# A two-block transformer kernel: block 1's residual held with features on partitions, and three feed-forward layers wholly in columns

## The chip, the cores and the metric

The kernel is one program on one core of a Trainium2 chip. The metric is the device time of one execution in microseconds. A core has TensorE (the profile's PE, its weight loads PEld), VectorE (DVE), ScalarE (ACT), GpSimd (POOL) and SyncE (SP), which here issues nearly all loads.

## What is computed

One sequence of 256 tokens with 1024 features goes through two blocks. All is float32. The parts that matter here:

```python
def rms_norm(x, g):
    y = xf * lax.rsqrt(jnp.mean(xf * xf, axis=-1, keepdims=True) + EPS)
    return (y * g).astype(x.dtype)
def swiglu_ffn(x, g, w_gate, w_up, w_down):      # 1024 -> 2816 -> 1024
    h = rms_norm(x, g)
    return (jax.nn.silu(h @ w_gate) * (h @ w_up)) @ w_down
# block 1
x = x + 0.5 * swiglu_ffn(x, ffn1_norm, ...)
h = rms_norm(x, mix_norm)
(aq, ak, av, iq, ik, iw, mx, mv, mi, mf, mo, ga, gb) = split_columns(h @ w_in)
ya = dsa_attention(...); yb = mlstm_branch(...)
merged = sigmoid(ga) * (ya @ w_proj_a) + sigmoid(gb) * (yb @ w_proj_b)
x = x + merged @ w_out
x = x + 0.5 * swiglu_ffn(x, ffn2_norm, ...)
# block 2: feed-forward with a norm before and after it, a mixer,
# cross attention to 256 memory rows, and a last feed-forward
```

## The kernel before

**Products.** Each product is made three times in a rounded format: a float32 operand is split into `hi` (rounded) and `lo` (the rest), and a product is hi·hi + lo·hi + hi·lo, all three added up in PSUM. The weights stream through once in 376 *units* of about 128x1024 values (512 KB): SP loads unit u into `stage[u % 6]`, ACT rounds it into `w_hi[u % 7]` (L1038), DVE subtracts to get `w_lo` (L1440), PE multiplies (L453) and signals `s.used`. `hi_to(n)` and `lo_to(n)` in the ACT and DVE programs are the places, written out by hand, where these two engines make the next weight parts, up to unit n; whatever stands behind such a call or behind a wait is queued.

**Forms.** In `rows` form the activations are the stationary operand and 512 weight columns stream: 12 matmuls a unit, tokens on the partitions of the result. In `cols` form the weights are stationary and 256 tokens stream: 24 matmuls a unit, features on the partitions of the result. Both stream 6,144 columns for a unit.

**Stages.** FFN 0, mixer 1 (`M1`), FFN 1, FFN 2, mixer 2 (`M2`), cross attention, FFN 3. An FFN is six blocks of 512 features (the last has 256), each four gate and then four up units, and then the down product, 22 units from `DOWN[n]`. Block 0 is in rows form and so is the down product; blocks 1 to 5 are in cols form. The result of block 0 (`act_rows`) is therefore turned by eight transposes after the second down unit.

**The residual** `m.x` has tokens on partitions. After each stage DVE adds the product (`add`, L1559), ACT squares with an accumulator, DVE and POOL make the inverse root (one number a token, a partition's scalar), DVE writes the normed rows to `xr` (`normed`, L1466), PE turns them (`norm_turn`, eight transposes for each of the two halves of tokens), ACT and DVE split the result into `h_hi` and `h_lo`. To hide this, the last six units before a norm (`tail`) and the first units behind it (`head`) are run in halves of tokens. In FFN 0 a longer variant works on the first block un-normed (`first_hi`, `first_lo`, `first_head`), and the normed activations are made for blocks 1 to 5 (`first_normed`).

**PSUM** is four pairs of banks; `free[pair]` names the semaphore that PE waits for before it writes a pair again. In FFN 0 to 2 gate uses pair 1 and up pair 0.

**Mixer 1** weaves the attention's, the index's and the mLSTM's small matmuls between its 55 units; PE waits at named semaphores there, among them `qkT` (ACT's copy of the turned queries, L1223), `mtd` (DVE's copy of a turned weight tile, L1835), `ybl` and `apt`. Results of the units leave PSUM through `evac` on ACT, with the sigmoid for `ga`, `gb` and `mo`.

## Time and profile before

| | us |
|---|---|
| median of three runs | 1120.12 |
| lowest, highest | 1116.64, 1124.43 |
| the profiled execution: its span, first to last instruction | 1114.4 |
| PE busy in it | 1104.9 (99%) |
| DVE busy | 720.3 (65%) |
| ACT busy | 562.5 (50%) |
| granted TensorE clock, mean | 0.999 |

The profile gives the profiled execution no other time than its span; the median of the runs is 5.7 us longer than that. A busy PE says little by itself, since matmuls overlap: what a unit costs is read from the distance of matmul starts in the timeline.

### The profile page before, as it was taken

How to read it: one execution, taken by the hardware profiler on the slowest of the kernel's cores; microseconds unless marked ns; L12 is line 12 of the kernel's file. 1: busy time of each engine (PE TensorE's matmuls, PEld its weight loads, DVE VectorE, ACT ScalarE, POOL GpSimd, SP SyncE). 2: the span in 40 equal slices, each digit the busy share in tenths (PEclk: the TensorE clock that was granted, in tenths of full speed). 3: DMA queues.
4: the chain of work that ended last, by engine and by line, in shares of the span. 5: the costliest groups of instructions: out<-in, count | busy, mean ns of one | idle time of the engine just before them, and what ended most of it. 6: DMA issues, size and time to landing. Idle time of an engine off the chain costs nothing.

```text
span 1114.4 us, 17847 instructions
## 1 busy us (share of the span) xinstructions
PE 1104.9 (99%) x7560; PEld 1007.3 (90%) x7560; DVE 720.3 (65%) x833; ACT 562.5 (50%) x743; POOL 51.3 (5%) x63
## 2 busy tenths in 40 slices
PE   8999999999999999999999999999999999999998
PEld 6999988988999899998889998889988987999986
DVE  7865644788967666664475666555868657666652
ACT  7554443467664454444444545445746446444441
POOL 0000000300000000000020000010201001000000
PEclk9999999999999999999999999999999999999999
DMA  8857655754465576666487576539355635766641
GB/s 279 295 176 212 193 175 137 224 164 135 126 197 165 176 247 188 203 183 201 133 287 222 156 245 187 187 119 346 114 170 175 204 114 179 237 188 191 199 141 38
DMA packets 112607, 209.19 MB, mean 188 GB/s; under 512 B 8848, under 2 KB 18192, under 8 KB 112400
## 3 DMA queue, kind: packets, MB, share of 16 engines
q1 hardware_dynamic: 109728, 198.53, 56.9%
q0 software_dynamic: 2512, 9.44, 2.6%
q8 instruction: 59, 0.97, 0.3%
q14 instruction: 20, 0.16, 0.0%
q10 hardware_dynamic: 288, 0.08, 0.0%
HBM read 206.98 MB, written 1.05 MB: 187 GB/s over the span
## 4 chain that ended last, share of the span: by engine, by line
PE 96%; DVE 2%; issue 1%; ACT 0%; DMA 0%; POOL 0%; DVEq 0%; POOLq 0%; ACTq 0%
PE pair L453 93%; PE pair L457 3%; DVE w_lo L1440 1%; DMA ident<-in_consts 0%; DVE xr L1466 0%; DVE x L1579 0%; DVE h_lo L1499 0%; POOL stat L2088 0%; ACT xr L1050 0%; ACT r_hi L1062 0%; DVE r_lo L1477 0%; POOL post_stat L2092 0%; ACT xr L1044 0%; DVEq L2181 0%; DVE y L1571 0%
## 5 line engine op out<-in xcount | busy, mean ns | idle before, releaser
L1440 DVE TENSOR_TENSOR w_lo<-stage,w_hi 128x1024 fp32r<-128x1024 f32 (+2 forms) x376 | 455.7, 1227 | 214.2 <-ACT w_hi L1038 212.1
L1038 ACT CAST w_hi<-stage 128x1024 fp32r<-128x1024 f32 (+2 forms) x376 | 387.2, 1045 | 290.2 <-PE pair L453 279.9
L453 PE MATMUL pair<-h_hi,w_hi 128*128 128x256 f32 x1504 | 418.2, 278 | 0.0
L453 PE MATMUL pair<-h_hi,w_lo 128*128 128x256 f32 x1504 | 416.0, 277 | 0.0
L453 PE MATMUL pair<-h_lo,w_hi 128*128 128x256 f32 x1504 | 415.9, 277 | 0.0
L453 PEld LDWEIGHTS pair<-h_hi,w_hi 128*128 128x128 f32 x1504 | 282.5, 188 | 4.3 <-issue 3.1
L453 PEld LDWEIGHTS pair<-h_hi,w_lo 128*128 128x128 f32 x1504 | 282.7, 188 | 0.0
L453 PEld LDWEIGHTS pair<-h_lo,w_hi 128*128 128x128 f32 x1504 | 282.4, 188 | 0.2
L453 PE MATMUL pair<-w_hi,f_hi 128*128 128x512 f32 x352 | 137.7, 391 | 0.0
L453 PE MATMUL pair<-w_lo,f_hi 128*128 128x512 f32 x352 | 137.1, 389 | 0.0
L453 PE MATMUL pair<-w_hi,f_lo 128*128 128x512 f32 x352 | 137.0, 389 | 0.0
L453 PE MATMUL pair<-w_hi,h_hi 128*128 128x512 f32 (+1 forms) x272 | 106.5, 392 | 0.5 <-DVE w_lo L1440 0.5
L453 PE MATMUL pair<-w_lo,h_hi 128*128 128x512 f32 (+1 forms) x272 | 105.5, 388 | 0.0
L453 PE MATMUL pair<-w_hi,h_lo 128*128 128x512 f32 (+1 forms) x272 | 105.3, 387 | 0.0
L453 PEld LDWEIGHTS pair<-w_lo,f_hi 128*128 128x128 f32 x352 | 66.1, 188 | 13.7
L453 PEld LDWEIGHTS pair<-w_hi,f_lo 128*128 128x128 f32 x352 | 66.1, 188 | 13.3
L453 PEld LDWEIGHTS pair<-w_hi,f_hi 128*128 128x128 f32 x352 | 66.1, 188 | 13.3
L1506 DVE TENSOR_TENSOR act_buf<-act_buf,pair 128x1024 f32<-128x1024 f32 (+1 forms) x40 | 44.6, 1115 | 32.5 <-ACT act_buf L1097 22.8
L453 PEld LDWEIGHTS pair<-w_hi,h_hi 128*128 128x128 f32 x272 | 51.1, 188 | 11.3 <-DVE w_lo L1440 0.7
L453 PEld LDWEIGHTS pair<-w_lo,h_hi 128*128 128x128 f32 x272 | 51.1, 188 | 10.5
L453 PEld LDWEIGHTS pair<-w_hi,h_lo 128*128 128x128 f32 x272 | 51.2, 188 | 10.0
L1108 ACT CAST f_hi<-act_buf 128x1024 fp32r<-128x1024 f32 (+1 forms) x20 | 19.3, 966 | 57.8 <-DVE act_buf L1506 57.8
(289 smaller groups left out, 941.4 us busy)
## 6 DMA issues: line engine op xcount, KB each, us to landing
stage<-in_ffn_w_up SPq DMA_DIRECT2D x88, 512.0 KB, 4.4
stage<-in_ffn_w_down SPq DMA_DIRECT2D x88, 512.0 KB, 3.9
stage<-in_ffn_w_gate SPq DMA_DIRECT2D x87, 512.0 KB, 4.4
stage<-in_w_in SPq DMA_DIRECT2D x52, 512.0 KB, 4.2
stage<-in_w_out SPq DMA_DIRECT2D x16, 512.0 KB, 4.0
stage<-in_xa_wkv SPq DMA_DIRECT2D x16, 512.0 KB, 5.0
stage<-in_xa_wq SPq DMA_DIRECT2D x8, 512.0 KB, 4.5
stage<-in_xa_wo SPq DMA_DIRECT2D x8, 512.0 KB, 5.6
```

What stands on the lines that cost most here:

```text
L453: return e.matmul(o, l, r, start=start, stop=stop, skip_group_check=True)
L457: return e.transpose(o, i_, m.ident[0:n, 0:n])
L1038: e.copy(m.w_hi[u % PLACES][:, 0:w], m.stage[u % STAGES][:, 0:w]).then_inc(s.hi, 1)
L1108: e.copy(flat(m.f_hi[n][:, 4 * b:4 * b + w // S, :]), buf).then_inc(s.fhi, 1)
L1440: e.tensor_tensor(m.w_lo[slot][:, 0:w], m.stage[u % STAGES][:, 0:w], m.w_hi[slot][:, 0:w].bitcast(F32), ALU.subtract).then_inc(s.lo, 1)
L1506: return e.tensor_tensor(buf, buf, src, ALU.mult)
```

## The change

`m.x` becomes `m.xT`, features on partitions, until FFN 2's down product. The input comes transposed (`xT`, one 128x256 tile for each 128 features). For the norms 0 to 3:

- ACT and DVE split gain times residual, without the inverse root, straight into `h_hi` and `h_lo` (`scaled_hi`, `scaled_lo`, one 128x256 tile each). No transposes.
- ACT squares the residual, DVE adds the squares up (`fold`), and PE sums over features by a product with a matrix of 1/1024 (`mean_squares`, one 256-column matmul and two of one column), which gives the mean square once along the free dimension and once on partitions.
- DVE adds epsilon (`variances`), ACT takes the square root, DVE the reciprocal and a Newton step of three operations (`inverse_roots`): 258 values on every partition, `rB`.
- The results of products are then multiplied by `rB`: in the FFNs the gate result on DVE before the sigmoid (`s.gr`, which frees the gate pair) and the down result in `update` (FFN 2: in the post norm) (up itself is not multiplied, so its factor is applied to the down result); in mixer 1 by ACT's scale where tokens are on partitions (`rows_evac`) and otherwise by six DVE operations (`by_rank`), after which ACT takes the sigmoid from SBUF.

FFN 0 to 2 have block 0 in cols form too, and FFN 0 and 1 the down product; so has mixer 1 its last product, `w_out`. FFN 2's down product stays in rows form, its order of chunks is now the natural one, and behind its second unit 16 transposes bring the residual back to tokens on partitions. `tail` and `head` are gone from norms 1 to 3: the units behind such a norm wait for `s.ulo`, two chunks of features at a time.

```diff
-                form = "rows" if n0 == 0 else "cols"
+                form = "rows" if n == 3 and n0 == 0 else "cols"
...
-                b = Block("rows", 512, 4, 4, m.f_hi[n], m.f_lo[n], pairs[2 + half])
-                for k in DOWN_ORDER:
+                last_first = n == 3
+                b = Block("cols" if n < 2 else "rows", 512, 4 if last_first else 0, 4 if last_first else FC, m.f_hi[n], m.f_lo[n], pairs[2 + half])
+                for k in DOWN_ORDER if last_first else range(0, FC, 2):
...
-        in_halves(d["w_out"], 0, (2, 3))
+        in_halves(d["w_out"], 0, (2, 3), "cols")
...
+    e.dma_start(m.xT[:, 0:1, :], d["xT"][:, 0:1, :]).then_inc(s.xin0, 16)
     load(0)
-    load(1)
-    e.dma_start(m.x[:, 1, left], d["x"][P:2 * P, left]).then_inc(s.x1_left, 16)
-    load(2)
-    load(3)
-    e.dma_start(m.x[:, 0, right], d["x"][0:P, right]).then_inc(s.x0_right, 16)
-    e.dma_start(m.x[:, 1, right], d["x"][P:2 * P, right]).then_inc(s.x1_right, 16)
+    e.dma_start(m.xT[:, 1:4, :], d["xT"][:, 1:4, :]).then_inc(s.xin1, 16)
+    for u in range(1, 4):
+        load(u)
+    e.dma_start(m.xT[:, 4:8, :], d["xT"][:, 4:8, :]).then_inc(s.xin2, 16)
...
+    def scaled_unit(u, i):
+
+        e.wait_ge(s.ulo, 8 * i + plan.units[u].k1)
+        unit(u)
+
+    def mean_squares(i):
+
         ps = take(2)
-        e.wait_ge(s.rt, 2)
+        e.wait_ge(s.one, 2)
+        e.wait_ge(s.ssum, i + 1)
+        mm(ps[:, 0:S], m.all_over_d[:], m.ssum, True, False)
         for t in range(T):
-            ins = mm(ps[:, t * P:(t + 1) * P], m.stat[:, t, 3:4].to_broadcast([P, P]), m.ident[:], t == 0, t == 1)
-        ins.then_inc(s.rb, 1)
-        free[2] = (s.xr, 4)
-        e.wait_ge(s.rlo, first_at(1, 1) + 2)
-        for u in range(5, 8):
-            unit(u)
+            ins = mm(ps[:, S + t:S + t + 1], m.ssum[:, t * P:(t + 1) * P], m.all_over_d[:, 0:1], False, t == 1)
+        ins.then_inc(s.stp, 1)
+        free[2] = (s.var, i + 1)
...
+    def ffn_by_columns(n, i, gate, up, d0, d1):
         F, DN = plan.F[n], plan.DOWN[n]
-        if i:
-            head(F, 7, i, 5, t1)
+        if n == 0:
+            first_unit()
+        at = 5 if n == 0 else 3
+        for j in range(8):
+            scaled_unit(F + j, i)
+            if j == at:
+                mean_squares(i)
+        free[gate], free[up] = (s.gr, 6 * n + 1), (s.prod, 6 * n + 1)
+        for b in range(1, 6):
+            nu = 4 if b < 5 else 2
+            for j in range(nu):
+                unit(F + 8 * b + j)
+            free[gate] = (s.gr, 6 * n + b + 1)
+            for j in range(nu):
+                unit(F + 8 * b + nu + j)
+            free[up] = (s.prod, 6 * n + b + 1)
+        for j in range(11):
+            if j % 2 == 0:
+                e.wait_ge(s.flo, 6 * n + j // 2 + 1)
+            unit(DN + j)
+            if n == 2 and j == 1:
+                for t, pair in enumerate((up, gate)):
+                    ps = take(pair)
+                    for k in range(DC):
+                        ins = turn(ps[:, k * P:(k + 1) * P], m.xT[:, k, t * P:(t + 1) * P])
+                    ins.then_inc(s.xbk, 1)
+                    free[pair] = (s.xrow, t + 1)
+            if n == 2 and j in (5, 7):
+                norm_turn(4, (j - 5) // 2, (gate, up)[(j - 5) // 2])
+        if n < 2:
+            for j in range(11, 22):
+                unit(DN + j)
+            free[d0], free[d1] = (s.xT, 8 * n + 2), (s.xT, 8 * n + 4)
         else:
-            first_head()
+            for j in range(11, 16):
+                unit(DN + j)
+            tail(DN + 16, (5,), 5, 1, 0)
...
+    def scaled_hi(i, k):
+
+        if i:
+            e.wait_ge(s.xT, 4 * (i - 1) + k // 2 + 1)
+        else:
+            e.wait_ge((s.xin0, s.xin1, s.xin1, s.xin1, s.xin2, s.xin2, s.xin2, s.xin2)[k], 16)
+        e.activation(m.h_hi[:, k, :], m.xT[:, k, :], ACT.Copy, scale=m.col(PRE_NORMS[i], k)).then_inc(s.uhi, 1)
+
+    def squares(i, p):
+
+        e.activation(m.sqT[:, 512 * p:512 * p + 512], flat(m.xT[:, 2 * p:2 * p + 2, :]), ACT.Square).then_inc(s.sqT, 1)
+
+    def new_norm(i, half):
+
+        for k in range(4 * half, 4 * half + 4):
+            scaled_hi(i, k)
+        for p in range(2 * half, 2 * half + 2):
+            squares(i, p)
+
+    def std_deviations(i):
+
+        e.wait_ge(s.var, i + 1)
+        e.activation(m.std, m.var, ACT.Sqrt).then_inc(s.std, 1)
+
+    def rows_evac(u_last, pair, out, func=ACT.Copy, nw=512):
+
+        e.wait_ge(s.rB, 2)
+        e.wait_ge(s.used, u_last + 1)
+        for t in range(T):
+            ins = e.activation(out[:, t, 0:nw], m.pair[pair][:, t * 512:t * 512 + nw], func, scale=m.rB[1][:, S + t:S + t + 1])
+        ins.then_inc(s.ev, 1)
...
+    def ffn_by_columns(n):
+        F = plan.F[n]
+        for b in range(6):
+            nu = 4 if b < 5 else 2
+            w = FF_BLOCKS[b][1] // P * S
+            buf = m.act_buf[n][b % 2][:, 0:w]
+            if b == 0:
+                hi_to(F + 8)
+                std_deviations((0, 2, 3)[n])
+            hi_to(F + 8 * b + gate_units(n, b) + 5)
+            e.wait_ge(s.silu, 6 * n + b)
+            e.wait_ge(s.gr, 6 * n + b + 1)
+            e.activation(m.act_rows[n][:, 0:w], buf, ACT.Sigmoid).then_inc(s.sig, 1)
+            hi_to(F + 8 * b + 2 * nu + 5)
+            e.wait_ge(s.prod, 6 * n + b + 1)
+            e.copy(flat(m.f_hi[n][:, 4 * b:4 * b + w // S, :]), buf).then_inc(s.fhi, 1)
...
+        def gate_sigmoid(n, g):
+            e.wait_ge(s.dev, 3 + n)
+            e.activation(g, g, ACT.Sigmoid).then_inc(s.ev, 1)
+
+        hi_to(U + 8)
+        std_deviations(1)
         hi_to(U + 9)
-        evac(U + 3, 1, flat(m.q_raw[:]))
+        rows_evac(U + 3, 1, m.q_raw)
...
-        evac(U + 14, 0, m.xpad[:, :, 3:3 + S], view=lambda ps: ps[:, :].rearrange("p (c s) -> p c s", c=4))
-
         e.wait_ge(s.zero, 1)
-        e.wait_ge(s.ev, 4)
+        e.wait_ge(s.dev, 2)
...
-            if j == 0:
-                evac(U + 34, 1, flat(m.gb[:, 0:4, :]), ACT.Sigmoid)
+            if j:
+                gate_sigmoid(j - 1, flat((m.ga, m.ga, m.gb)[j - 1][:, (0, 4, 0)[j - 1]:(4, 8, 4)[j - 1], :]))
             hi_to(U + min(42 + j, 44))
         att_out(0, 2, flat(m.ya_hi[:]))
-        evac(U + 38, 0, flat(m.gb[:, 4:8, :]), ACT.Sigmoid)
+        gate_sigmoid(3, flat(m.gb[:, 4:8, :]))
...
+    scaled_hi(0, 0)
+    hi_to(1, 0)
+    for k in range(1, 4):
+        scaled_hi(0, k)
     hi_to(4, 0)
-    e.wait_ge(s.x0_left, 16)
-    square(m.x, 0, 0)
+    squares(0, 0)
     hi_to(5, 0)
-    e.wait_ge(s.x1_left, 16)
-    square(m.x, 1, 0)
-    e.wait_ge(s.x0_right, 16)
-    square(m.x, 0, 1)
-    e.wait_ge(s.x1_right, 16)
-    square(m.x, 1, 1)
-    first_hi(0, 1, [0, 1])
-    hi_to(6, 0)
-    first_hi(1, 1, [0, 1])
+    squares(0, 1)
+    new_norm(0, 1)
     hi_to(9, 0)
-    for j in range(4):
-        first_norm_hi(j)
-    ffn(0, 0, 1, 0, 2, 3)
-    add_ffn_tail(0, 0, 1, 0)
+    ffn_by_columns(0)
+    by_columns_tail(0, 1)
...
+    def scaled_lo(i, k):
+
+        e.wait_ge(s.uhi, 8 * i + k + 1)
+        e.scalar_tensor_tensor(m.h_lo[:, k, :], m.xT[:, k, :], m.col(PRE_NORMS[i], k), m.h_hi[:, k, :].bitcast(F32),
+                               ALU.mult, ALU.subtract).then_inc(s.ulo, 1)
+
+    def fold(i, p):
+
+        all_, one = m.sqT[:, 0:512], m.sqT[:, 512 * p:512 * p + 512]
+        e.wait_ge(s.sqT, 4 * i + p + 1)
+        if p > 1:
+            e.wait_ge(s.fold, 3 * i + p - 1)
+        e.tensor_tensor(all_, all_, one, ALU.add).then_inc(s.fold, 1)
+        if p == 3:
+            e.wait_ge(s.fold, 3 * i + 3)
+            e.tensor_tensor(m.ssum, m.sqT[:, 0:S], m.sqT[:, S:2 * S], ALU.add).then_inc(s.ssum, 1)
+
+    def variances(i):
+
+        e.wait_ge(s.stp, i + 1)
+        e.tensor_scalar(m.var, m.pair[2][:, 0:S + T], EPS, None, ALU.add).then_inc(s.var, 1)
+
+    def inverse_roots(i):
+
+        r = m.rB[i][:]
+        e.wait_ge(s.std, i + 1)
+        link(e.reciprocal(r, m.std))
+        linked()
+        link(e.tensor_tensor(m.std, r, r, ALU.mult))
+        linked()
+        link(e.scalar_tensor_tensor(m.std, m.std, -0.5, m.var, ALU.mult, ALU.mult))
+        linked()
+        e.scalar_tensor_tensor(r, m.std, 1.5, r, ALU.add, ALU.mult).then_inc(s.rB, 1)
+        e.wait_ge(s.rB, i + 1)
+
+    def update(stage, i, p, pair, weight, buf=None):
+
+        xv, src = flat(m.xT[:, 2 * p:2 * p + 2, :]), m.pair[pair][:, 512 * (p % 2):512 * (p % 2) + 512]
+        if buf is None:
+            e.scalar_tensor_tensor(xv, src, weight, xv, ALU.mult, ALU.add).then_inc(s.xT, 1)
+            return
+        tmp = buf[:, 512 * (p % 2):512 * (p % 2) + 512]
+        link(e.scalar_tensor_tensor(tmp.rearrange("p (c s) -> p c s", c=2), src.rearrange("p (c s) -> p c s", c=2), weight,
+                                    bcast(m.rB[i][:, 0:S], 1, 2), ALU.mult, ALU.mult))
+        linked()
+        e.tensor_tensor(xv, xv, tmp, ALU.add).then_inc(s.xT, 1)
...
+    def by_columns_tail(n, i):
+        DN, E = plan.DOWN[n], plan.DOWN[n] + 22
+        own = (0, 2)[n]
+        lo_to(DN + 16)
+        for half in range(2):
+            e.wait_ge(s.used, DN + 11 * half + 11)
+            for p in (2 * half, 2 * half + 1):
+                update(2 * n, own, p, 2 + half, 0.5, m.act_buf[n][half])
+            for k in range(4 * half, 4 * half + 4):
+                scaled_lo(i, k)
+            if half == 0:
+                fold(i, 1)
+                lo_to(E + 3)
+        fold(i, 2)
+        fold(i, 3)
+        lo_to(E + 5)
...
+    def ffn_by_columns(n, i, gate, up):
         F = plan.F[n]
-        if i:
-            norm_lo(i, 1, t1)
+        for b in range(6):
+            nu = 4 if b < 5 else 2
+            w = FF_BLOCKS[b][1] // P * S
+            k = 4 * b
+            buf = m.act_buf[n][b % 2][:, 0:w]
+            last = F + 8 * b + gate_units(n, b) - 1
+            if b == 0:
+                lo_to(F + (8 if n == 0 else 7))
+                variances(i)
+                lo_to(F + (9 if n == 0 else 8))
+                inverse_roots(i)
+            if n or b:
+                lo_to(last + 6)
+            e.wait_ge(s.used, last + 1)
+            e.tensor_tensor(buf.rearrange("p (c s) -> p c s", s=S), m.pair[gate][:, 0:w].rearrange("p (c s) -> p c s", s=S),
+                            bcast(m.rB[i][:, 0:S], 1, w // S), ALU.mult).then_inc(s.gr, 1)
+            last = F + 8 * b + 2 * nu - 1
+            lo_to(last + 6)
+            e.wait_ge(s.sig, 6 * n + b + 1)
+            e.tensor_tensor(buf, buf, m.act_rows[n][:, 0:w], ALU.mult).then_inc(s.silu, 1)
+            e.wait_ge(s.silu, 6 * n + b + 1)
+            e.wait_ge(s.used, last + 1)
+            e.tensor_tensor(buf, buf, m.pair[up][:, 0:w], ALU.mult).then_inc(s.prod, 1)
+            f_hi, f_lo = m.f_hi[n][:, k:k + w // S, :], m.f_lo[n][:, k:k + w // S, :]
+            e.wait_ge(s.fhi, 6 * n + b + 1)
+            e.tensor_tensor(flat(f_lo), buf, flat(f_hi).bitcast(F32), ALU.subtract).then_inc(s.flo, 1)
...
+        def by_rank(n, u_last, pair, out):
+            e.wait_ge(s.used, u_last + 1)
+            e.tensor_tensor(out, m.pair[pair][:, :].rearrange("p (c s) -> p c s", s=S), bcast(m.rB[1][:, 0:S], 1, 4), ALU.mult).then_inc(s.dev, 1)
+
+        lo_to(U + 7)
+        variances(1)
+        lo_to(U + 8)
+        inverse_roots(1)
...
         lo_to(U + 15)
+        by_rank(0, U + 10, 1, m.iqT[:])
         e.wait_ge(s.ikt, 1)
...
         pick(0, 4)
+        by_rank(1, U + 14, 0, m.xpad[:, :, 3:3 + S])
         lo_to(U + 19)
...
         e.reciprocal(m.den[:], m.den[:]).then_inc(s.rden, 1)
+        by_rank(2, U + 26, 1, m.ga[:, 0:4, :])
         for pr in range(2):
...
+        by_rank(3, U + 30, 0, m.ga[:, 4:8, :])
         att_mask(0, 1, 1, 2, m.sc_a, masks(1))
```

## Rows read from the trace of the kernel before

**Rows 1.** The page, engines: busy us, share, instructions; then the chain by engine.
```profile
PE 1104.9 (99%) x7560; PEld 1007.3 (90%) x7560; DVE 720.3 (65%) x833; ACT 562.5 (50%) x743; POOL 51.3 (5%) x63
...
PE 96%; DVE 2%; issue 1%; ACT 0%; DMA 0%; POOL 0%; DVEq 0%; POOLq 0%; ACTq 0%
```

**Rows 2.** Timeline of PE: start us, us, engine, line, operation. One rows unit.
```profile
149.71 0.39 PE L453 MATMUL pair<-w_hi,f_lo 128*128 128x512 f32 x1
...
151.97 0.39 PE L453 MATMUL pair<-w_lo,f_hi 128*128 128x512 f32 x1
```

**Rows 3.** Timeline of PE, cols form, 24 matmuls apart: mixer 1, then mixer 2.
```profile
299.90 0.28 PE L453 MATMUL pair<-h_hi,w_hi 128*128 128x256 f32 x1
...
302.62 0.28 PE L453 MATMUL pair<-h_hi,w_hi 128*128 128x256 f32 x1
...
764.63 0.28 PE L453 MATMUL pair<-h_hi,w_hi 128*128 128x256 f32 x1
...
767.45 0.28 PE L453 MATMUL pair<-h_hi,w_hi 128*128 128x256 f32 x1
```

**Rows 4.** The chain in order of time: start us, us, what; norm 2.
```profile
371.17 0.87 PE pair L457 x8
372.05 11.00 PE pair L453 x48
383.05 0.87 PE pair L457 x8
```

**Rows 5.** Timeline of PE at norm 1, second half of tokens.
```profile
198.40 1.23 PE L457 MATMUL pair<-ident,xr 128*128 128x128 f32 x8 [0.20 <-DVE xr L1466]
```

**Rows 6.** Timeline of PE: full float32 matmuls of 256 columns.
```profile
815.20 1.89 PE L453 MATMUL pair<-xr,pw 128*128 128x256 f32 x8
```

**Rows 7.** Timeline of DVE: reciprocals of 8 and of 4 columns.
```profile
286.28 0.20 DVE L1641 RECIPROCAL tot_a<-tot_a 128x8 f32<-128x8 f32 x1
...
308.24 0.17 DVE L1641 RECIPROCAL tot_a<-tot_a 128x4 f32<-128x4 f32 x1
```

**Rows 8.** Timeline of ACT around a change of its function table.
```profile
301.80 1.05 ACT L1038 CAST w_hi<-stage 128x1024 fp32r<-128x1024 f32 x1 [2.04 <-PE pair L453]
302.87 1.28 ACT L1167 ACT_TABLE_LOAD   x1
304.16 0.51 ACT L1167 ACTIVATE big<-big,nmax_a 128x256 f32<-128x256 f32 x1
```

**Rows 9.** Timeline of mixer 1: DVE, ACT and PE around `qkT`.
```profile
242.57 1.22 DVE L1440 TENSOR_TENSOR w_lo<-stage,w_hi 128x1024 fp32r<-128x1024 f32 x1
...
241.86 2.08 ACT L1220 ACTIVATE xr<-xpad,par 128x256 f32<-128x256 f32 x4
...
244.79 1.10 ACT L1223 ACTIVATE qT<-pair,par 128x1024 f32<-128x1024 f32 x1
...
246.95 0.38 PE L457 MATMUL pair<-ident,q_nrm 128*128 128x128 f32 x2
```

**Rows 10.** Timeline of mixer 1: DVE's copy and the PE matmuls that read it.
```profile
287.97 0.51 DVE L1835 COPY wt<-pair 128x384 f32<-128x384 f32 x1
...
288.62 1.58 PE L453 MATMUL pair<-mv,wt 128*128 128x128 f32 x12
```

**Rows 11.** Timeline of the first 46 us: PE at block 1's first matmul; DVE.
```profile
32.92 0.28 PE L453 MATMUL pair<-h_hi,w_hi 128*128 128x256 f32 x1
...
38.28 1.40 DVE L1509 SCALAR_TENSOR_TENSOR act_rows<-pair,stat,act_rows 128x512 f32<-128x512 f32 x2
```

**Rows 12.** The page, costliest groups: busy us, mean ns of one, idle before.
```profile
L1440 DVE TENSOR_TENSOR w_lo<-stage,w_hi 128x1024 fp32r<-128x1024 f32 (+2 forms) x376 | 455.7, 1227 | 214.2 <-ACT w_hi L1038 212.1
L1038 ACT CAST w_hi<-stage 128x1024 fp32r<-128x1024 f32 (+2 forms) x376 | 387.2, 1045 | 290.2 <-PE pair L453 279.9
```

**Rows 13.** Groups of DVE by form: 256-column operations with a partition's scalar.
```profile
L1754 DVE SCALAR_TENSOR_TENSOR xr<-xpad,par,xr 128x256 f32<-128x256 f32 x12 | 5.6, 484 | 0.3
```

**Rows 14.** DMA in the first 20 us, by half microsecond.
```profile
GB/s 0 0 0 42 143 190 348 366 365 337 344 279 311 377 406 389 373 340 299 303 352 406 414 414 401 401 410 397 381 389 385 393 385 393 389 381 377 393 365 348
```

507 lines of the change are left out of this document (192 added, 315 removed).

## The prediction

> **What bounds the kernel now.** I read the engines and the chain first. PE is busy for 99% of the span, and the chain that ended last runs 96% of its length over PE [rows 1]. DVE (65%) and ACT (50%) are far from full, so what they gain or lose counts only where PE waits for them. A busy PE proves nothing yet, so next comes the timeline of PE. Between the two matmuls of 512 columns shown lie ten intervals in 151.97 - 149.71 = 2.26 us, so 0.2267 us each and 2.72 us for a unit of 12 [rows 2]. 24 matmuls of 256 columns take 302.62 - 299.90 = 2.72 us [rows 3]. The 376 units alone are so 1,023 of the 1,114 us, and the rest is small matmuls, transposes and the start. The change streams exactly as many unit columns as before. It can win only what stands between units, and lose only where PE comes to wait.
>
> **Rows to columns: nothing.** 76 units change form: block 0 of three FFNs (8 units' worth each, 24), two down products (44) and `w_out` (8). Each costs 2.72 us in either form [rows 2, 3], so the sum is 0. Bounds: with a cost c for every weight load, 512a + c = 0.2267 and 256a + c = 0.1133 give c = 0.000. The upper bound is the pace of a stretch of mixer 2, where 24 matmuls took 767.45 - 764.63 = 2.82 us [rows 3] in the same form at the same granted clock; 76 x 0.10 = 8 us if the changed units ran so. I take 0, since the three FFNs' own column units are of the first kind.
> A rule speaks against this edit. The Trainium skill (TensorE: Matmul & The Clock Gate, Back-to-back issue gap) says that the spacing is set by the weight load and the matmul together, 81 ns at 128 columns and 131 ns at 512. A straight line between them gives, as an estimate from that page, 98 ns at 256: 2.35 us against 1.57 us a unit, and 59 us more for 76 units. The trace does not agree, as the two rows above are equal to a hundredth.
>
> **Transposes removed: -9.0 us.** Nine groups of eight transposes go: three of `act_rows`, two for each of norms 1 to 3, 0.87 us each [rows 4], 7.8 us. The four units in halves between them cost 11.00 us against 48 x 0.2267 = 10.88 [rows 4], so entering and leaving such a group costs up to 0.1 us more; I take 0.07, 0.7 us for nine. Norm 1 also had a real wait: its second group took 1.23 instead of 0.87 us and began 0.20 us late [rows 5], 0.5 us. Sum 9.0, bounds 8.3 and 9.7. The DVE, ACT and POOL chain behind these groups goes too, but PE did not wait for it elsewhere.
>
> **Matmuls added: +3.7 us.** The 16 transposes in FFN 2's down product are two groups of the size above, 1.9 us. `mean_squares` is one full float32 matmul of 256 columns, 1.89 / 8 = 0.24 us [rows 6], and two of one column, between nothing and the same 0.24 each. I take 0.6 us with the entry, bounds 0.3 and 0.8. Three of the four stand in a full PE queue: 1.8 us. The fourth is in the head, below.
>
> **Norms 1 to 3, PE's new wait for `ulo`.** The units behind the norm need chunks 0 to 3 of the features first, which come from the half product finished 11 units earlier (norm 2: two units earlier). Chunks 4 and 5 are wanted two units behind the end, 5.44 us. DVE's way there is two `update`s of two 512-column operations at 0.70 [rows 11], 2.8 us, or one each at norm 2, where two weight parts of 1.13 may stand ahead instead, and then two `scaled_lo` of 0.48 [rows 13]: 3.8 us, and some 4.1 with ACT's tiles. Slack 1.3 us and more: 0. `lo_to` has let PE have four more units by then, so the queued weight parts do not matter.
>
> **The root's chain.** From the end of `mean_squares` to a free gate pair: `variances` 0.5, square root 0.5, the reciprocal, three operations of 0.48 = 1.45 [rows 13], the gate product 1.13 to 1.23 [rows 12], and up to two weight parts on DVE. A reciprocal of 258 columns is not in the trace. Those of 8 and 4 columns took 0.20 and 0.17 us [rows 7], 7.5 ns a column; times 258, and the 0.14 that is left, 2.1 us. The lower bound is an ordinary 256-column operation, 0.48; the upper 2.3. Sum 5.7, with weight parts 8. In FFN 1 and 2 PE wants the pair four units, 10.9 us, later; in mixer 1, where ACT takes the place of DVE with two operations of 0.65, after the three narrow units, 8.3 us, and there the sum is 7.0. Both are hidden, the second by 1.3 us only. Every FFN changes ACT's function table twice. The load took 1.28 us, 0.02 us behind a cast, and the next activation began at once [rows 8], and no PE wait follows from it since the load can go ahead of the wait. The Trainium skill (ScalarE: Activation LUTs, What ACT_TABLE_LOAD costs) adds 1.38 us of drain to every switch; by that the head's stall below would be 1.4 us longer. The trace shows no such gap.
>
> **The head: +0.6 us.** Before, block 1's first matmul was at 32.92 us [rows 11]. Now PE begins earlier, without a transpose, but the weights come no faster: DMA moves 0.15 to 0.2 MB a half microsecond from 3 us on [rows 14], and the 3.2 MB of input and five units are in by about 12.5 us, as before (the slices up to there add up to 3.6 MB, which has the small tables and a part of the next unit in it). The smaller first tile and `params` ahead of `ident` on ACT's queue only bring the first unit forward; `ident` is first wanted in mixer 1. From there on I follow ACT: weight part 4 until 13.5, a square 0.65, four tiles of 0.5, two squares, then casts at 0.95 [rows 12]; unit 6's is done at 19.2. DVE: a `fold` that waits for the second square stands ahead of weight part 4, then four tiles, part 5 at 19.4, two folds and a sum, part 6 at 22.3. PE starts unit 6 there, 25.0, `mean_squares` 25.6, units 7 and 8 until 31.1. The root's chain ends at 33.5: here DVE's part 10 must come before the root, ACT's cast 10 stands behind the square root, and that costs 2.1 us in series. PE waits 2.4 us for the gate pair and starts block 1 at 33.5. Bounds: with the short reciprocal and no wait 31.1 (-1.8); with a later fold, or a slower start of PE at half clock, 36 (+3).
>
> **Mixer 1: +2.7 us.** Six `by_rank` of 1.2 us are added to DVE and six evacuations leave ACT, four of which come back as sigmoids. PE has two thin places.
> - `xpad`: ACT began the four taps at 241.86 itself. Now they wait for `by_rank(1)`, which stands behind the picks where a weight part began at 242.57, so it ends at 243.8. The taps, a cast and `qT` follow, and `qT` ends not at 245.89 but at 247.9, where PE wanted it at 246.95 [rows 9]. +1.1 us.
> - `mtd`: DVE's copy ended at 288.48, and PE's matmuls that read it began at 288.62, straight behind the unit before [rows 10]. `by_rank(2)` is put ahead of that copy: +1.2 us. What then is late shifts with PE.
> Two further waits (`ybl` and the last `apt`) I put at 0.4 us together. The lower bound of all is 0 if DVE has idle time ahead of both, the upper 6 if the other by_ranks are also exposed.
>
> **Sum.** -9.0 + 3.7 + 0.6 + 2.7 = -2.0 us: a span of 1112.4 us, and against the median of 1120.1, which is 5.7 us over the profiled span, 1118.1 us. Of what else moves nothing is on the path: POOL loses three gain loads and six small roots and is busy for 5% [rows 1], and the memory rows' gain is loaded earlier. A measurement here tells 1% (11 us) from no change.
>
> **Rivals.**
> - *Bigger gain.* DVE has room ahead of its three thin places and the reciprocal is cheap: head -1.8 and mixer 0 in place of 0.6 and 2.7, -7.1 us, 1113. For it: DVE is idle for 214 us ahead of the weight parts [rows 12]. Against: in mixer 1 the two rows of PE and DVE touch [rows 10]. 0.17. Over 1%, 11 us, would need an idle PE that the chain doesn't show: 0.05 more.
> - *Slower: doubled weight loads.* Place: the 76 units. Each now has 24 loads, and if they run at mixer 2's pace the price is 8 us, so 1126. It decides from 2.0 / 76 = 0.026 us a unit. By the page's rule above it would be 59 us more, 1177. For: the 2.82 us [rows 3]. Against: 2.72 in the same form elsewhere. 0.09, of which 0.01 for the page's.
> - *Slower: DVE as the bound in mixer 1.* With 7.3 us more work the look-ahead of weight parts is used up after 290 us, PE waits for `w_lo`, and with the two stalls the mixer loses some 8 instead of 2.7 us: 1123. It decides when DVE's look-ahead of weight parts is spent, whose depth there the calls of `lo_to` put at two to five units, 5 to 14 us; the price is my estimate from the 7.3 us less what idle time takes up. 0.12.
> - *The moves are not hidden at the norms:* PE waits 2 us at each of three, +6: 1124. 0.08.
>
> **Chances.** Forecast 0.49 (1115 to 1121 by the bounds of its terms), bigger gain 0.22, the three slower ones 0.29. Over 1% faster only a part of the second: 0.05; over 1% slower, the loads' page rule, two slower rivals at once or a head that stands: 0.08; within 1% 0.87. The range 1111 to 1127 leaves out a tenth on either side.
>
> **What would show it.** Right: column units of FFN 0's down product at 0.113 us a matmul; no transposes at norms 1 to 3; in the waits of PE some 2.4 us for `act_buf` at 31 us, 1 us each near `qT` and `wt` in mixer 1; `RECIPROCAL` of 258 columns at 2 us. Wrong: PE waits on `h_lo` or `w_lo` behind a norm, a clock under 1.00 behind the head's stall, or a pace of 0.118 us in the changed units.

## The result: 1132.5 us, slower by 1.2%, and where it went

The changed kernel took 1132.47 us (median of 4 runs, 1130.61 to 1132.61), the kernel before, on the same chip, 1118.47. The ratio is 1.0123, 95% interval 1.0096 to 1.0150. Forecast were 1118.1 us, within 1% with 0.87; over 1% slower had 0.08. The profiled span is 1130.6 us against 1114.4, 16.2 us more, at the same granted clock (0.999).

First the page of the changed kernel, lines that answer to [rows 1, 12].
```profile
PE 1116.8 (99%) x8418; PEld 1056.3 (93%) x8418; DVE 756.0 (67%) x864; ACT 564.4 (50%) x738; POOL 45.2 (4%) x52
...
L1465 DVE TENSOR_TENSOR w_lo<-stage,w_hi 128x1024 fp32r<-128x1024 f32 (+2 forms) x376 | 452.1, 1226 | 221.0 <-ACT w_hi L1056 219.9
L1056 ACT CAST w_hi<-stage 128x1024 fp32r<-128x1024 f32 (+2 forms) x376 | 381.9, 1043 | 242.4 <-PE pair L455 230.3
```
PE is 11.9 us busier, though it streams no more unit columns; DVE and ACT still have over 220 us of idle time ahead of the weight parts. So most of the loss is no wait. PE's waits are the ones that were forecast, and they are small (line waited for: us in total, times, longest).
```profile
PE pair L455 <- DVE act_buf L1583: 1.7, 1, 1.7
...
PE pair L455 <- DVE w_lo L1465: 1.4, 2, 0.9
...
PE pair L455 <- DVE wt L1903: 1.0, 1, 1.0
PE pair L459 <- ACT qT L1261: 0.9, 1, 0.9
```
What is left is the pace. The timeline of PE, two rows 24 matmuls of 256 columns apart in each case: the down product of layer 0; layer 1 ahead of the norm's matmuls, these themselves, and behind them; layer 3, whose code is unchanged.
```profile
145.49 0.28 PE L455 MATMUL pair<-f_lo,w_hi 128*128 128x256 f32 x1
...
148.37 0.28 PE L455 MATMUL pair<-f_lo,w_hi 128*128 128x256 f32 x1
...
382.53 0.28 PE L455 MATMUL pair<-h_hi,w_hi 128*128 128x256 f32 x1
...
385.25 0.28 PE L455 MATMUL pair<-h_hi,w_hi 128*128 128x256 f32 x1
...
388.65 0.59 PE L455 MATMUL pair<-xr,all_over_d 128*128 128x256 f32 x2
389.08 0.50 PE L455 MATMUL pair<-all_over_d,xr 128*128 128x1 f32 x4
...
400.13 0.28 PE L455 MATMUL pair<-h_hi,w_hi 128*128 128x256 f32 x1
...
402.96 0.28 PE L455 MATMUL pair<-h_hi,w_hi 128*128 128x256 f32 x1
...
981.52 0.28 PE L455 MATMUL pair<-h_hi,w_hi 128*128 128x256 f32 x1
...
984.35 0.28 PE L455 MATMUL pair<-h_hi,w_hi 128*128 128x256 f32 x1
```
The lines show three paces of the same instruction: 2.72, 2.83 and 2.88 us for 24, or 113.3, 117.8 and 120.0 ns each, with nothing between them to wait for. Each holds through whole stages. The account of the 16.2 us, with the paces read from the ends of all 376 units (us a unit, before and after; the last column is units times the difference):

| stage | units | before | after | us |
|---|---|---|---|---|
| down products, layers 0 and 1 | 44 | 2.72 | 2.88 | +7.0 |
| layer 1 behind the norm | 39 | 2.72 | 2.83 | +4.2 |
| layer 2 behind the norm | 39 | 2.72 | 2.83 | +4.2 |
| layer 3, columns blocks | 36 | 2.72 | 2.83 | +3.8 |
| mixer 2, columns products with `h` | 12 | 2.83 | 2.72 | -1.3 |
| everything else | | | | -1.7 |

The forecast for everything else was -2.0.

### The profile page after: what moved, and what is told of

Read it like the earlier page. It is cut to its first block, busy times and chain, and to the rows that moved or that the text cites. A ratio compares the mean times of both kernels' runs of the same rounds, so it can differ in the third digit from the quotient of the medians.

```text
span 1130.6 us, 19589 instructions
## 1 busy us (share of the span) xinstructions
PE 1116.8 (99%) x8418; PEld 1056.3 (93%) x8418; DVE 756.0 (67%) x864; ACT 564.4 (50%) x738; POOL 45.2 (4%) x52
## 4 chain that ended last, share of the span: by engine, by line
PE 93%; DVE 4%; issue 1%; ACT 1%; DMA 0%; POOL 0%; SPq 0%; DVEq 0%; POOLq 0%; ACTq 0%
PE pair L455 91%; PE pair L459 2%; DVE w_lo L1465 1%; DMA x<-in_xT 0%; DVE work L1809 0%; DVE x L1657 0%; DVE xr L1491 0%; DVE top L1807 0%; DVE work L1792 0%; ACT w_hi L1056 0%; DVE dm L1838 0%; DVE dm L1778 0%; DVE den L1843 0%; DVE r_low L1519 0%; ACT xr L1071 0%
## 5 line engine op out<-in xcount | busy, mean ns | idle before, releaser
L455 PE MATMUL pair<-h_hi,w_hi 128*128 128x256 f32 x1760 | 493.9, 281 | 4.1 <-DVE act_buf L1583 1.7
L455 PE MATMUL pair<-h_lo,w_hi 128*128 128x256 f32 x1760 | 490.9, 279 | 0.0
L455 PE MATMUL pair<-h_hi,w_lo 128*128 128x256 f32 x1760 | 490.9, 279 | 0.0
L455 PE MATMUL pair<-f_hi,w_hi 128*128 128x256 f32 x352 | 99.6, 283 | 0.0
L455 PE MATMUL pair<-f_hi,w_lo 128*128 128x256 f32 x352 | 99.6, 283 | 0.0
L455 PE MATMUL pair<-f_lo,w_hi 128*128 128x256 f32 x352 | 99.6, 283 | 0.0
L455 PE MATMUL pair<-w_hi,f_hi 128*128 128x512 f32 x176 | 68.9, 392 | 0.0
L455 PE MATMUL pair<-w_lo,f_hi 128*128 128x512 f32 x176 | 68.6, 390 | 0.0
L455 PE MATMUL pair<-w_hi,f_lo 128*128 128x512 f32 x176 | 68.5, 389 | 0.0
L455 PEld LDWEIGHTS pair<-f_hi,w_hi 128*128 128x128 f32 x352 | 67.6, 192 | 0.0
```

What stands on the lines that cost most here:

```text
L455: return e.matmul(o, l, r, start=start, stop=stop, skip_group_check=True)
```

## Experiments

"Pace" is always the median time of a unit of 24 matmuls in a stage. "After" is the changed kernel, and each edit is to it unless said.

**1 and 2. How much of it is chance?** Both kernels once more, unchanged. 

> The unchanged kernel before, once more with a profile. Theory A (a pace per stage that an execution falls into): the stages in columns form run at 2.72 or 2.83 us a unit, and not in the same stages as in the first profile (there all at 2.72 but the start of mixer 2 at 2.83); the span moves by about 4 us for each feed-forward layer that is slow. Rival B (the pace belongs to the program): the same stages at the same pace, mixer 2 at 2.83, all else at 2.72, span within 1 us of 1114.

> The unchanged changed kernel, once more with a profile. Theory A: the down products of the first two layers again at 2.88 us a unit, but the 2.83 of layers 1, 2 and 3 may be 2.72 in some of them. Rival B: 2.88 and 2.83 in the same stages as in its first profile, span within 1 us of 1130.6.

Measured: before 1117.94 us, after 1130.56 us. Down products 2.88 and layers 1 and 2 at 2.83 again; but layer 3 was now at 2.72 and mixer 2 at 2.83 in the second run of after, and mixer 2 at 2.72 in the one of before. Layer 3 of after, second profile:
```profile
982.02 0.28 PE L455 MATMUL pair<-h_hi,w_hi 128*128 128x256 f32 x1
...
984.74 0.28 PE L455 MATMUL pair<-h_hi,w_hi 128*128 128x256 f32 x1
```
So two of the table's lines are drawn anew in each execution (mixer 2 and layer 3, 1.3 and 3.8 us), and three belong to the change, 15.4 us.

**3. Where the moving tile stands.** The kernel sets where a tile begins in a partition by the remainder of its address on 512 bytes: 448 for the weights, 128 for `h` (`H_REST`), 448 for `f` (`F_REST`), the activations that the down product reads. In the columns form `f` is the moving operand and a weight tile the stationary one.
```diff
-            self.f_hi.append(sb(f"f_hi{n}", [P, FC, S], F32R, F_REST))
-            self.f_lo.append(sb(f"f_lo{n}", [P, FC, S], F32R, F_REST))
+            rest = H_REST if n < 2 else F_REST
+            self.f_hi.append(sb(f"f_hi{n}", [P, FC, S], F32R, rest))
+            self.f_lo.append(sb(f"f_lo{n}", [P, FC, S], F32R, rest))
```


> The changed kernel with the activations f_hi and f_lo of layers 0 and 1 placed at byte 128 of 512 instead of 448 in each partition, where h_hi and h_lo stand, away from the 448 of the weight tiles. Theory (placement): stationary and moving operand with the same remainder collide in columns form; the 44 units of the two down products go from 2.88 to 2.72 us, 7 us less. Rival (the columns form itself is slower with 11 pairs of chunks in one accumulation, or with these tiles): 2.88 stays and the time stays at the changed kernel's, ratio 1.012.

Measured: 1129.47 us, ratio 1.0089 (1.0060 to 1.0117). This interval and that of the change, 1.0096 to 1.0150, overlap, so the time alone does not settle it; the trace does. Layer 0's down product is at 2.72; layer 1's at 2.83, the pace its gate and up units came in with:
```profile
146.16 0.28 PE L456 MATMUL pair<-f_hi,w_hi 128*128 128x256 f32 x1
...
148.88 0.28 PE L456 MATMUL pair<-f_hi,w_hi 128*128 128x256 f32 x1
...
517.56 0.28 PE L456 MATMUL pair<-f_hi,w_hi 128*128 128x256 f32 x1
...
520.39 0.28 PE L456 MATMUL pair<-f_hi,w_hi 128*128 128x256 f32 x1
```
The 2.88 goes with the tile's place. And the middle pace, once entered, is carried from stage to stage: here through layer 1's down product and into layer 2 (the four units ahead of its norm at 2.83, which in after are at 2.72).

**4. A short stop.**
```diff
             if j == at:
                 mean_squares(i)
+                if i > 1:
+                    e.wait_ge(s.var, i + 1)
```


> The changed kernel in which TensorE waits behind the mean squares of norms 2 and 3 until VectorE has read them (about 0.8 us each). Theory (a slow pace begins behind those small matmuls and lasts until TensorE next stands still, as it did at unit 9 of layer 0): layers 1 and 2 run at 2.72 us a unit from there instead of 2.83, 2 x 39 x 0.107 = 8.3 us less, 1.6 us more for the waits, net 6.7 us less. Rival (the pace is the stage's or the execution's, whatever stands ahead): 2.83 stays in both and the time is 1.6 us longer.

Measured: 1130.04 us (1.0066 to 1.0153). The wait made the unit 0.7 us longer and changed nothing else, both layers at 2.83.

**5 and 6. The one-column matmuls.** In 5 (first diff) they are left out for norms 0 and 2, whose values nobody reads; in 6 (second) they go first.
```diff
-        mm(ps[:, 0:S], m.all_over_d[:], m.ssum, True, False)
-        for t in range(T):
+        ins = mm(ps[:, 0:S], m.all_over_d[:], m.ssum, True, i in (0, 2))
+        for t in range(T if i in (1, 3) else 0):
```
```diff
-        mm(ps[:, 0:S], m.all_over_d[:], m.ssum, True, False)
         for t in range(T):
-            ins = mm(ps[:, S + t:S + t + 1], m.ssum[:, t * P:(t + 1) * P], m.all_over_d[:, 0:1], False, t == 1)
+            mm(ps[:, S + t:S + t + 1], m.ssum[:, t * P:(t + 1) * P], m.all_over_d[:, 0:1], t == 0, False)
+        ins = mm(ps[:, 0:S], m.all_over_d[:], m.ssum, False, True)
```


> The kernel after the change, with the two one-column matmuls of mean_squares left out for norms 0 and 2 (their roots are then made over 256 columns instead of 258); for norms 1 and 3 they stay. Norm 0's row roots and norm 2's are read by nobody, so nothing else changes. In the three profiles so far of this code (after, after again, f at remainder 128) every unit of 24 matmuls behind mean_squares(2) and mean_squares(3) took 2.83 us instead of 2.72, and PE went on so to the end of the 39 units of that stage. Theory A (the one-column matmuls shift TensorE's weight loads against its matmuls, and the shift stays): feed-forward layer 1 (behind norm 2) runs at 2.72 and layer 2 (behind norm 3) stays at 2.83, so that the profile holds its own control; 39 x 0.107 = 4.2 us less, about 1126.5. Theory B (the 256-column matmul in full float32 does it, or a short stop of PE): both layers stay at 2.83 and the time at about 1130.5 less 0.1. Theory C (the pace is drawn anew in each execution and has nothing to do with mean_squares): layers 1 and 2 differ from earlier profiles without order.

> The kernel after the change, with the order in mean_squares turned round: the two one-column matmuls first, the 256-column one last. Nothing is left out. Theory A (what follows the one-column matmuls directly decides): both layers 1 and 2 run at 2.72, 78 x 0.107 = 8.3 us less, about 1122. Theory B (the full-float32 matmul puts PE into the slower pace wherever it stands): both stay at 2.83, about 1130.5. If only one of the layers changes, neither holds and the pace depends on the arrival time as well.

Measured: 1132.48 and 1131.84 us, ratios 1.0154 (1.0122 to 1.0185) and 1.0134 (1.0108 to 1.0160). Layers 1 and 2 at 2.83 in both: theory A fell twice. In the norm's place the 256-column float32 matmul alone is enough (run 9 has another float32 one, with other tiles, that is not). In run 5 layer 0 was at 2.83 too, from its stop at unit 9 on, where in after and in run 6 it was at 2.72; so that stage is drawn as well, 3.8 us.

**7. A long stop.** As 4, for the whole root.
```diff
+                    e.wait_ge(s.rB, i + 1)
```


> The kernel after the change, where PE waits behind mean_squares(2) and (3) until the DVE has made the whole root (s.rB), some 4 to 5 us, not the 0.7 us of the run that waited for the mean squares alone. In layer 0 PE stood 2.0 us at unit 9 of its own and ran at 2.72 from there. Theory A (a standstill of about 2 us or more ends the slower pace): layers 1 and 2 run at 2.72 behind the wait, 76 x 0.107 = 8.1 us saved against some 9 us of waiting, so 1129 to 1133. Theory B (a standstill does not end it, something else at unit 9 did): 2.83 stays, about 1139.

Measured: 1141.41 us. PE stood still for 4.72 us in each layer, as expected (4 to 5). But the units took 10.59 and 10.70 us beside 3.70, some 7 us more, since the granted clock was 0.50 for 6.8 us in each, from within the stop until some 4.5 us behind it. Layer 1: PE's first matmul behind the stop, and the stretch at half clock (us, busy times of PE, PEld, DVE, ACT and POOL, granted clock, DMA share, GB/s):
```profile
395.94 0.58 PE L455 MATMUL pair<-h_hi,w_hi 128*128 128x256 f32 x1 [4.72 <-DVE r_low L1527]
...
393.60:400.30 6.70, 4.36 (x20) 4.37 (x21) 4.54 (x6) 1.94 (x2) 0.00 (x0) 0.50 0.60 195
```
Behind it, with the clock back at 1.00, layer 1 came out at 2.72, layer 2 at 2.83:
```profile
408.35 0.28 PE L455 MATMUL pair<-h_hi,w_hi 128*128 128x256 f32 x1
...
411.07 0.28 PE L455 MATMUL pair<-h_hi,w_hi 128*128 128x256 f32 x1
...
611.09 0.28 PE L455 MATMUL pair<-h_lo,w_hi 128*128 128x256 f32 x1
...
613.92 0.28 PE L455 MATMUL pair<-h_lo,w_hi 128*128 128x256 f32 x1
```
So such a stop, with the clock's fall, doesn't reliably mend the pace. One run can't say more; that the pace is drawn anew there fits layer 0, where behind the stop of 1.7 to 2.1 us at unit 9 the pace was 2.72 in eight profiles and 2.83 in three (runs 5, 11 and 12).

**8 and 18. The place, turned round.** h at 448 (the diff), then h and, for layers 0 and 1, f at 192.
```diff
+X_REST = 448
...
-        self.h_hi = sb("h_hi", [P, DC, S], F32R, H_REST)
-        self.h_lo = sb("h_lo", [P, DC, S], F32R, H_REST)
+        self.h_hi = sb("h_hi", [P, DC, S], F32R, X_REST)
+        self.h_lo = sb("h_lo", [P, DC, S], F32R, X_REST)
```


> The kernel after the change, with h_hi and h_lo, the moving operands of the gate, up and mixer-in products, placed at remainder 448 of 512 bytes, where the weight tiles and f stand, instead of 128; f stays at 448. Theory A (a columns unit whose moving tile stands at the weights' remainder runs at 2.88 us, as the down products of layers 0 and 1 did until f was moved to 128): all gate and up units in columns, layers 0 to 3, and w_out run at 2.88: some 165 units x 0.16 less the 0.107 that 115 of them have already, 14 to 20 us more, about 1146. Theory B (only f's own place or its distance matters): gate and up units stay at 2.72 and 2.83, about 1130.5.

> The kernel after the change with h, and f of layers 0 and 1, at remainder 192 of 512 bytes instead of 128, as far from the weights' 448 as can be; no idle matmuls. The same kernel with both at 128 took 1129.5 us. Theory A (the middle pace comes from how near the moving tile is to the weight tile): no stage shows 2.83, and the time is 1129.5 - 8.4 less what mixer 2 and layer 3 have, so about 1117. Theory B (the middle pace belongs to the order in which PE meets the units and not to the distance): layers 1 and 2 are at 2.83 again and the time is 1126 to 1131. Theory C (128 is a chosen place and 192 is worse): paces over 2.83, over 1135.

Measured: 1153.10 us, and 1152.67 us (ratio 1.0307, 1.0286 to 1.0329). In both all columns units of layers 0 to 3 ran at 2.88, and so did `w_out`; the eight units just ahead of `w_out`, whose moving tiles (`ya`, `yb`) stay at 128, ran at 2.72 in the same executions. With h at 448, a unit of layer 1:
```profile
411.64 0.28 PE L456 MATMUL pair<-h_lo,w_hi 128*128 128x256 f32 x1
...
414.52 0.28 PE L456 MATMUL pair<-h_lo,w_hi 128*128 128x256 f32 x1
```
So the place is the cause of the 2.88, but my reason for it was wrong: 192 is farthest from the weights' 448 and just as bad. Of the three tried, 128 alone lets the fast pace be. Which places do, and by what rule, stays open.

**9. One matmul more in the kernel before.**
```diff
                 unit(F + 8 * b + j)
+                if n == 1 and b == 1 and j == 1:
+                    mm(take(d0)[:, 0:S], m.ident[:], m.causal[:], True, True)
+                if n == 2 and b == 1 and j == 1:
+                    mm(take(d0)[:, 0:S], m.h_hi[:, 0, 0:P], m.h_hi[:, 1, :], True, True)
```


> The kernel before the change, with one matmul more in each of two feed-forward layers, behind the second unit of block 1, into a pair that nobody reads then. In layer 1 it is in full float32 (128x128 ident against the 256 columns of causal), in layer 2 it is float32r, like its neighbours (a piece of h_hi against 256 columns of h_hi). Nothing is left out. Theory A (a full-float32 matmul between float32r units puts TensorE into the slower pace of 117.8 ns per 256 columns, which then stays until the form or a stop ends it): layer 1 runs at 2.83 us a unit from that place on, 34 units x 0.107 = 3.6 us, and layer 2 stays at 2.72; 1117.5 + 3.6 + 0.6 + 0.1 = about 1121.8. Theory B (any break of the even train of matmuls does it): both layers go to 2.83, about 1125. Theory C (it needs something of the new code): both stay at 2.72, about 1118.

Measured: 1119.93 us, and the opposite of theory A: layer 1 (the first, full float32) stayed, layer 2 (float32r) changed.
```profile
438.96 0.28 PE L453 MATMUL pair<-h_hi,w_hi 128*128 128x256 f32 x1
...
441.68 0.28 PE L453 MATMUL pair<-h_hi,w_hi 128*128 128x256 f32 x1
...
620.20 0.28 PE L453 MATMUL pair<-h_lo,w_hi 128*128 128x256 f32 x1
...
623.03 0.28 PE L453 MATMUL pair<-h_lo,w_hi 128*128 128x256 f32 x1
```
The middle pace needs nothing of the new code: one matmul of another pair of tiles is enough. And full float32 by itself is not the cause, since the one in layer 1 left 2.72 as it was.

**10 and 15. Leaving and entering.** In 10, behind the norms of after, one idle matmul of 512 columns in layer 1, and in layer 2 four of 256 whose both operands are the weight tile. In 15, in the kernel before, one from h or four from the weight tile at set places.
```diff
+                    for q in range(4):
+                        mm(m.pair[2][:, 512:512 + S], w[:, 0:P], w[:, 256:256 + S], True, True)
```


> The kernel after the change, with idle matmuls behind mean_squares and ahead of the next unit. In layer 1: one float32r matmul of 512 columns of the next unit's weights (0.23 us). In layer 2: four float32r matmuls of 256 columns whose moving operand is the weight tile itself, at the weights' remainder 448 (some 0.5 us). Nothing is left out. The down products of layers 0 and 1 ran at 2.88 with their moving tile at that remainder, and the units behind them came out at 2.72, though the ones ahead had run at 2.83. Theory A (a few matmuls at the slowest pace take TensorE out of the middle one): layer 2 runs at 2.72 behind them, 4.1 - 0.5 = 3.6 us less. Theory B (a matmul of another length does): layer 1 at 2.72, 4.1 - 0.2 = 3.9 us less. If neither, both stay at 2.83 and the time is 1131.

> The kernel before the change with idle matmuls in two feed-forward layers. Layer 1: one float32r matmul with both operands from h ahead of the up units of block 1, and four with both from the weight tile ahead of block 3. Layer 2: one from the weight tile ahead of the up units of block 1, four ahead of block 3. Theory A (one matmul whose two operands share a remainder throws TensorE into 2.83, four bring it back to 2.72): layer 1 is at 2.83 from its unit 12 to 23 and at 2.72 from 24 on; layer 2 the same. Theory B (the number or the kind does not decide, it is drawn anew at each break): the stretches come out in no such order. Theory C (only a pair from h does it): layer 2 stays at 2.72 throughout.

Measured: 1129.21 and 1119.70 us. In 10 layer 2 went to 2.72 and layer 1 stayed at 2.83. In 15, layer 1: the one from h, the pace behind it, the four from the weights, the pace behind them.
```profile
408.35 0.28 PE L461 MATMUL pair<-h_hi 128*128 128x256 f32 x1
...
424.72 0.28 PE L461 MATMUL pair<-h_hi,w_hi 128*128 128x256 f32 x1
...
427.55 0.28 PE L461 MATMUL pair<-h_hi,w_hi 128*128 128x256 f32 x1
...
442.39 0.64 PE L461 MATMUL pair<-w_hi 128*128 128x256 f32 x4
...
469.41 0.28 PE L461 MATMUL pair<-h_hi,w_hi 128*128 128x256 f32 x1
...
472.13 0.28 PE L461 MATMUL pair<-h_hi,w_hi 128*128 128x256 f32 x1
```
2.83 and then 2.72, as expected. But in layer 2, one from the weights left 2.72 as it was, and the four threw it from 2.72 to 2.83. The four do not mend the pace, they turn it over: so it reads here, and the next runs bear it out.

**11 and 12. The norm in float32r.** The 256-column norm matmul in float32r (the sum over the features is rounded by it), the one-column ones left out for norms 0 and 2; 12 also has f at 128. 
```diff
+        self.ssum = Space(nc, sb.at + 2048)("ssum", [P, S], F32R)
         self.xr = sb("xr", [P, T, D])
...
-        self.all_over_d = sb("all_over_d", [P, P])
+        self.all_over_d = sb("all_over_d", [P, P], F32R)
```


> The kernel after the change, with the 256-column matmul of mean_squares in float32r (the sum over the features is written as float32r, which rounds it, and the matrix of 1/D as well), and the one-column matmuls left out for norms 0 and 2, where nobody reads them; for norms 1 and 3 these stay in full float32. Theory A (it is the full-float32 matmul that puts TensorE into the slower pace): layer 1, behind norm 2, now runs at 2.72; layer 2, behind norm 3 whose one-column matmuls are still in full float32, says whether two short ones do it as well. 39 x 0.107 = 4.2 us, or 8.3 if both, and some 0.7 us for each of four norms since the matmul takes 0.11 us instead of 0.87: 1131 - 4.2 - 2.5 = 1124, or 1120. Theory B (any break in the train does it): both layers at 2.83, about 1128.

> The run above with f_hi and f_lo of layers 0 and 1 at remainder 128 as well. If the two paces are the whole loss: 44 x 0.16 = 7.0 us less again than the run above, if the stages ahead leave at 2.72, so about 1117 (layer 1 alone mended) or 1113 (both), against 1117.5 before: the change would then be at the 1118.1 minus what the shorter norms give. If something else costs time too, it stays above 1120.

Measured: 1127.66 us (1.0072 to 1.0147) and 1123.44 us (ratio 1.0055, 1.0034 to 1.0075). 12, layers 1 and 2:
```profile
401.02 0.28 PE L457 MATMUL pair<-h_hi,w_hi 128*128 128x256 f32 x1
...
403.75 0.28 PE L457 MATMUL pair<-h_hi,w_hi 128*128 128x256 f32 x1
...
592.81 0.28 PE L457 MATMUL pair<-h_hi,w_hi 128*128 128x256 f32 x1
...
595.64 0.28 PE L457 MATMUL pair<-h_hi,w_hi 128*128 128x256 f32 x1
```
Layer 1, with only the float32r matmul, keeps the pace it came with (2.72 in 12; in 11 it came with 2.83 and kept that). Run 3 differs from 12 in the norm's matmuls alone, came into layer 1 at 2.72 as well and left the norm at 2.83; leaving out the one-column ones did not help (run 5). So it is the float32 matmul of 256 columns, in the norm's place, that leads layer 1 into the middle pace. Layer 2, with one-column float32 matmuls, goes to 2.83. The expectation of run 12 forgot that layer 0 can draw 2.83 behind its own stall, and it did.

**13, 14 and 16. Four at many places.** 13 is run 12 and 16 is run 3 with the four ahead of six columns units; 14 is the kernel before with them ahead of two. 

> The kernel with f at remainder 128 and the norms' 256-column matmul in float32r, and four idle float32r matmuls of 256 columns, both operands from the weight tile (one remainder), ahead of six columns units: the first of block 1 in layer 0, of w_out, of the up products of block 0 in layers 1 and 2 (right behind the norm), of the first columns block of mixer 2, and of block 1 in layer 3. Their result is overwritten. Theory A (four such matmuls always leave the middle pace, as in layer 2 of e10): all six stages run at 2.72; profile after 1131 - 7.0 (down) - 4.2 - 4.2 - 4.0 (layers 1, 2, 3) - 1.9 (shorter norms) + 6 x 0.4 = 1112 in span, 1114 in time, and the scatter between executions is less than the 10 us of the run before. Theory B (e10 was chance): stages in 2.83 remain, and the time stays at 1120 to 1125.

> The kernel before the change with the same four matmuls ahead of two units only, the first columns block of mixer 2 and block 1 of layer 3, where the middle pace was seen in some executions. Theory A: both stages at 2.72 in every execution; what they cost (0.8 us) stands against 1.5 us in mixer 2 and 4.0 in layer 3 in about half the executions: 1115.5 to 1117, and a range within 3 us. Theory B: no change in scatter, 1118.5.

> The kernel after the change, with f at remainder 128 and the same six groups of four idle matmuls, the norms as they are (full float32, one-column matmuls kept). Nothing is left out. Theory A: all stages at 2.72: 1132.5 - 7.0 - 4.2 - 4.2 - 4.0 + 2.4 = 1115.5, beside 1117.5 before: the change then does what the forecast's other terms said (1118.1 - 1120.1 = -2.0). Theory B: 1122 or more.

Measured: 1125.43 (1.0036 to 1.0095), 1122.13 (ratio 1.0023, 0.9999 to 1.0047) and 1122.83 us (1.0034 to 1.0078). They are failures of theory A, and the best evidence for turning over. `w_out` went from 2.83 to 2.72 in 16 and from 2.72 to 2.83 in 13; layers 1 and 2 went to 2.72; mixer 2 and layer 3 came out at 2.83 in all three. In 11 places of runs 10, 13, 15, 16 and 17 (the next) the pace ahead is known, and behind the four it was the other one, 11 times. In four of them (`w_out` in 13 and 16, both layers of 15) the units ahead show it. In the other seven the four stand right behind a norm's matmuls, and the pace ahead is inferred from what the same norm left in the other runs. That ahead of mixer 2 and layer 3, behind rows products, is not known. Nor did the scatter shrink: run 13 ranged over 13.6 us, run 14 over 9.0.

**17. Four only where the other runs had 2.83.**
```diff
+def COLLIDE(p, u):
+    return 4 if u in (p.F[1] + 4, p.F[2] + 4) else 0
...
+        for _ in range(COLLIDE(plan, u)):
+            mm(ps[:, 0:S], w_h[:, 0, 0:P], w_h[:, 0, P:P + S], True, True)
```


> The kernel after the change with f of layers 0 and 1 at remainder 128 and four idle matmuls from the weight tile in two places only, ahead of the up units of block 0 in layers 1 and 2, behind the norm's full-float32 matmul. Nothing is left out. Theory A (the norm's matmul always leaves 2.83, four idle ones turn it into 2.72): D0, F1, D1 and F2 at 2.72 in the profile; by the median after, 1132.5 - 7.0 - 8.4 + 0.8 = 1117.9, and no slower than the kernel before by more than 0.3%. The predicted 1118.1 would then stand for the change once its pace is mended. Theory B (part of the 14 us lies elsewhere): 1121 or more.

Measured: 1115.82 us (1114.40 to 1125.17, 12 runs) beside 1118.66 before; ratio 0.9998, 0.9975 to 1.0022. All columns stages of layers 0 to 3, `w_out` and those of mixer 2 are at 2.72 in the profile. Layers 1 and 2:
```profile
398.22 0.28 PE L460 MATMUL pair<-h_hi,w_hi 128*128 128x256 f32 x1
...
400.94 0.28 PE L460 MATMUL pair<-h_hi,w_hi 128*128 128x256 f32 x1
...
589.99 0.28 PE L460 MATMUL pair<-h_hi,w_hi 128*128 128x256 f32 x1
...
592.71 0.28 PE L460 MATMUL pair<-h_hi,w_hi 128*128 128x256 f32 x1
```
All that the change had lost is back. It is no faster than the kernel before: the interval holds 1. The draws remain: three of the twelve executions took 1123 to 1125 us, the other nine at most 1117.2.

## Why the prediction was wrong, step by step

- **The step that failed: "Rows to columns: nothing".** It put 76 units at 0 with an upper bound of 8 us, and the rival of doubled loads at 0.09. The 44 down units cost +7.0 (run 3 gives the pace back in layer 0). Worse, the bound counted only units that change form. The norm's matmuls, new in the middle of a columns train, put 78 units of layers 1 and 2 into the slower pace of [rows 3], +8.4, most of them with unchanged code (in run 12 the float32r one leaves layer 1 at 2.72, and run 17 takes it back in both). I had that pace in a row and read it as a trait of mixer 2; it was one of two paces, and which one that stage had in the profile was chance (2.72 in runs 1, 9 and 15). My sign that spoke against it, 2.72 in the same form elsewhere, said only that the fast pace exists. The sign of being wrong that it named, 0.118 us in the changed units, came for the last units of block 0 in layers 1 and 2; the down units were worse, at 0.120. Why these matmuls lead into the slower pace stays open.
- **Transposes removed, -9.0:** not taken apart by a run, but the unit ends on both sides of each place, less the paces and the norms' matmuls, give about -9.4, within the bounds.
- **Matmuls added, +3.7:** a norm's took 3.70 - 2.72 = 0.98 us with its unit, not 0.6, outside the bounds. The float32 matmul of 256 columns is 0.43 (388.65 to 389.08), not 0.24, and two of one column 0.37. The reading of [rows 6] was wrong: a float32 matmul of this size leaves two records (x2 above for one `mm`), so the eight are the four matmuls of that loop, 1.89 / 4 = 0.47 us each. +1.1 for three.
- **The root and the head, +0.6:** right within 0.2. The reciprocal took 1.76 us (forecast 2.1), PE waited 1.7 us for the gate pair (2.4) and began block 1 at 33.67 us (33.5).
```profile
29.21 1.76 DVE L1519 RECIPROCAL r_low<-xr 128x258 f32<-128x258 f32 x1
```
- **Norms, `ulo`:** right, no wait of PE for it. **Mixer 1, +2.7:** the two waits came at the two places, 0.9 us for `qT` (1.1) and 1.0 for `wt` (1.2), and made their units 1.1 and 1.2 us longer. The 0.4 us for two further waits did not come.
- **Luck.** That everything else came to -1.7 against -2.0 is in part misses that cancel: the norms' matmuls +1.1 and the head +0.2, against -0.4 for the transposes and -0.4 for the mixer. And the 5.7 us between span and median were no fixed cost: where the record has both, the time of an execution is 1.8 to 3.4 us above its span. The rest of the 5.7 was that the profiled execution was quicker than the median one.
- **The page's rule on spacing.** The rows of after give 120.0 ns at 256 columns at worst and 113.3 at best, against 226.7 for 512 [rows 2]: at most 0.16 us a unit. By the estimate from the Trainium skill (TensorE: Matmul & The Clock Gate, Back-to-back issue gap) it would have been 0.78 us, 59 us for the 76 units; no run shows that. It pointed at the edit that failed, but for another reason.
